# Loading each weight piece of a mixture-of-experts encoder in two halves, and freeing it in halves

### What is the reference?

```python
for i in range(DEPTH):                      # DEPTH = 2
    if i % 2 == 0:
        x = x + diff_attention(rms_norm(x, attn_norm[j]), diff_w_in[j], ..., diff_w_out[j], ...)
    else:
        x = x + conformer_conv(rms_norm(x, conv_norm[j]), conv_w_in[j], ..., conv_w_out[j], ...)
    x = x + hier_moe(rms_norm(x, ffn_norm[i]), ..., moe_w_gate[i], moe_w_up[i], moe_w_down[i])

# in hier_moe: t is 256 x 1024, w_gate[e] and w_up[e] 1024 x 512, w_down[e] 512 x 1024
for e in range(N_EXPERTS):                  # 32
    hid = jax.nn.silu(t @ w_gate[e]) * (t @ w_up[e])
    y = y + combine[:, e:e + 1] * (hid @ w_down[e])
```

### Which lines change?

Each piece is loaded by two transfers of 1 MB. For expert pieces (two-dimensional sources, 128 rows of 16 KB) they are the two column halves of every row, 8 KB each. For each half SyncE waits until the half in the same place has been read: the gate, up and down products signal `piece_used` after the first half of their blocks c (or f), and again after the last. For attention and convolution pieces there are two transfers as well, but one wait, and their products raise `piece_used` by two at the end; the lengths of their runs in HBM stay. A place is full when its semaphore has risen by 32 instead of 16, and all other waits on `piece_used` are rescaled. Products still wait for whole pieces.

```diff
@@ load
-                if not isinstance(place, int) or place >= RING:
-                    sp.wait_ge(piece_used, place - RING + 1)
-                sp.dma_start(ring[slot][:], src).then_inc(arrived[slot], 16)
+                later = not isinstance(place, int) or place >= RING
+                if len(src.shape) == 2:
+
+                    for half in range(2):
+                        if later:
+                            sp.wait_ge(piece_used, 2 * place - 2 * RING + 1 + half)
+                        cols = slice(2048 * half, 2048 * (half + 1))
+                        sp.dma_start(ring[slot][:, cols], src[:, cols]).then_inc(arrived[slot], 16)
+                else:
+                    if later:
+                        sp.wait_ge(piece_used, 2 * place - 2 * RING + 2)
+                    n = src.shape[1] // 2
+                    for half in range(2):
+                        sp.dma_start(ring[slot][:, 2048 * half:2048 * (half + 1)],
+                                     src[:, n * half:n * (half + 1)]).then_inc(arrived[slot], 16)
@@ has_arrived
-            eng.wait_ge(arrived[place % RING], 16 * (place // RING + lap + 1))
+            eng.wait_ge(arrived[place % RING], 32 * (place // RING + lap + 1))
@@ up (gate and up products of an expert)
-                    mm.then_inc(piece_used, 1)
+                        if c in (KC // 2 - 1, KC - 1):
+                            mm.then_inc(piece_used, 1)
@@ down
-                    mm.then_inc(piece_used, 1)
+                        if f in (FC // 2 - 1, FC - 1):
+                            mm.then_inc(piece_used, 1)
@@ silu (ScalarE), as an example of the other waits
-                    act.wait_ge(piece_used, up_at(l, e) + 1)
+                    act.wait_ge(piece_used, 2 * up_at(l, e) + 2)
...
```

More of the change, by code:

```diff
@@ L463, in attention @@
                                        start=(c == 0), stop=(c == KC - 1))
-                    mm.then_inc(A["qkv"] if n % 2 == 0 else piece_used, 1)
+                    mm.then_inc(*((A["qkv"], 1) if n % 2 == 0 else (piece_used, 2)))
                     for k in turned_beside(n):
@@ L486, in out_product @@
                     if 3 in pieces and (half, t) != (0, 0):
-                        mm.then_inc(piece_used if t == 1 else A["first_tile"], 1)
+                        mm.then_inc(*((piece_used, 2) if t == 1 else (A["first_tile"], 1)))
                 for j in range(len(ROUNDS), UNITS + LAG):
@@ L545, in convolution @@
                         if j == 3:
-                            mm.then_inc(piece_used, 1)
+                            mm.then_inc(piece_used, 2)
                         elif gate:
@@ L569, in convolution @@
                 packed_taps(PE_CONV[1])
-                add_to_mean(5).then_inc(piece_used, 2)
+                add_to_mean(5).then_inc(piece_used, 4)
                 for j in PE_CONV:
@@ L893, in attention @@
                     else:
-                        act.wait_ge(piece_used, ATT_BASE + n // 2 + 1)
+                        act.wait_ge(piece_used, 2 * (ATT_BASE + n // 2 + 1))
                     at = IN_ORDER[n // 2] * 512
@@ L927, in sigmoid @@
                     if j == 3:
-                        act.wait_ge(piece_used, CONV_BASE + 2)
+                        act.wait_ge(piece_used, 2 * (CONV_BASE + 2))
                     else:
@@ L1020, in down_out @@
                 def down_out(e, odd):
-                    act.wait_ge(piece_used, down_at(l, e) + 1)
+                    act.wait_ge(piece_used, 2 * down_at(l, e) + 2)
                     for hf in range(2):
@@ L1117, in join @@
                     else:
-                        dve.wait_ge(piece_used, pieces)
+                        dve.wait_ge(piece_used, 2 * pieces)
                     for n in range(2):
```

### What does the profiler show before the change?

The page is one execution under the profiler, slowest core; times in us unless marked ns, Lnnn a source line. Parts: engine busy times, 40 slices in busy tenths (PEclk is TensorE's granted clock), DMA queues, the critical chain, the costliest instruction groups (busy, mean ns, idle before and its releaser), DMA issues.

```text
span 1225.2 us, 19277 instructions
## 1 busy us (share of the span) xinstructions
PE 1162.3 (95%) x8020; PEld 659.9 (54%) x8020; DVE 300.5 (25%) x776; ACT 261.2 (21%) x609; POOL 48.7 (4%) x51
## 2 busy tenths in 40 slices
PE   6998999999999999899989999999999999999898
PEld 3445557555555544444448855655555555544443
DVE  3455353111111111111128953411111111111111
ACT  2257420111111111111123661111111111111111
POOL 0000000020000000000002810000000000000000
PEclk9999999999999999999999999999999999999999
DMA  9893026999999999999999333599999999999996
GB/s 336 275 347 138 31 107 263 416 415 408 428 427 429 428 428 428 429 428 431 428 400 414 143 138 137 184 420 422 428 426 427 429 428 428 428 428 428 428 428 263
DMA packets 54595, 436.57 MB, mean 356 GB/s; under 512 B 16273, under 2 KB 16625, under 8 KB 29969
## 3 DMA queue, kind: packets, MB, share of 16 engines
q1 hardware_dynamic: 53296, 434.10, 85.7%
q10 hardware_dynamic: 576, 1.05, 0.2%
q0 software_dynamic: 672, 0.71, 0.2%
HBM read 434.79 MB, written 1.05 MB: 356 GB/s over the span
## 4 chain that ended last, share of the span: by engine, by line
PE 75%; DMA 20%; ACT 2%; DVE 1%; issue 1%; SPq 0%; ACTq 0%; DVEq 0%
PE psum L666 28%; DMA ring<-in_moe_w_up 19%; PE psum L697 13%; PE psum L708 8%; PE psum L462 6%; PE psum L543 5%; PE psum L482 2%; PE psum L653 2%; PE psum L588 2%; PE psum L676 2%; DMA ring<-in_diff_w_in 1%; PE psum L372 1%; PE psum L610 1%; PE psum L389 1%; PE psum L528 1%
## 5 line engine op out<-in xcount | busy, mean ns | idle before, releaser
L666 PE MATMUL psum<-ring,scratch 128*64 128x256 f32 x4096 | 476.5, 381 | 22.4 <-DMA ring<-in_moe_w_gate 13.7
L666 PEld LDWEIGHTS psum<-ring,scratch 128*64 128x64 f32 x4096 | 285.4, 137 | 192.1 <-issue 52.7
L697 PE MATMUL psum<-ring,scratch 128*64 128x512 f32 x1024 | 231.4, 593 | 9.7 <-DMA ring<-in_moe_w_down 8.1
L1442 DVE TENSOR_TENSOR scratch<-scratch,psum 128x256 f32<-128x256 f32 x64 | 38.5, 602 | 514.0 <-ACT scratch L1013 514.0
L697 PEld LDWEIGHTS psum<-ring,scratch 128*64 128x64 f32 x1024 | 73.0, 137 | 131.5 <-issue 122.0
L1024 ACT ACTIVATE scratch<-psum 64x512 f32<-64x512 f32 x128 | 75.7, 592 | 312.7 <-PE psum L697 311.2
L708 PE MATMUL psum<-scratch,router_w 128*128 128x512 f32 x256 | 118.4, 605 | 2.8 <-ACT scratch L1024 2.8
L462 PE MATMUL psum<-ring,hT 128*128 128x512 f32 x192 | 86.8, 604 | 0.9 <-DMA ring<-in_diff_w_in 0.9
L1017 ACT ACTIVATE scratch<-psum 128x256 f32<-128x256 f32 x64 | 24.6, 384 | 261.4 <-PE psum L676 261.4
L708 PEld LDWEIGHTS psum<-scratch,router_w 128*128 128x128 f32 x256 | 46.0, 189 | 62.0 <-issue 62.0
L1013 ACT ACTIVATE scratch<-psum 128x256 f32<-128x256 f32 x64 | 24.6, 384 | 189.2 <-PE psum L666 189.2
(11 more groups left out here) (187 smaller groups left out, 646.2 us busy)
## 6 DMA issues: line engine op xcount, KB each, us to landing
ring<-in_moe_w_gate SPq DMA_DIRECT2D x64, 2048.0 KB, 26.5
ring<-in_moe_w_up SPq DMA_DIRECT2D x64, 2048.0 KB, 27.8
ring<-in_moe_w_down SPq DMA_DIRECT2D x64, 2048.0 KB, 28.3
ring<-in_diff_w_in SPq DMA_DIRECT2D x6, 2048.0 KB, 19.6
ring<-in_conv_w_in SPq DMA_DIRECT2D x4, 2048.0 KB, 31.2
ring<-in_diff_w_out SPq DMA_DIRECT2D x2, 2048.0 KB, 16.1
ring<-in_conv_w_out SPq DMA_DIRECT2D x2, 2048.0 KB, 21.2
x<-in_x SPq DMA_DIRECT2D x2, 512.0 KB, 4.8
```

Of the source, the lines that this page charges most:

```text
L666: mm = pe.matmul(psum[hf * SLOTS:(hf + 1) * SLOTS, bank, col:col + 256], rows_in[:, c, :], w[:, c, hf * 256:(hf + 1) * 256], start=(c == 0 ...
L697: mm = pe.matmul(psum[hf * SLOTS:(hf + 1) * SLOTS, 5, :], moe["hidT"][:, f, :], w[:, f, hf * 512:(hf + 1) * 512], start=(f == 0), stop=(f ...
L1442: V.tensor_tensor(moe["hid"].rearrange("q c k -> q k c"), moe["silu"].rearrange("q (k c) -> q k c", c=FC), psum[:, bank, 256:512].rearrang ...
```

### How fast was the old version?

| What | us |
| --- | --- |
| median of 3 runs (1222.34 to 1225.95) | 1222.57 |
| the profiled execution, its own time | 1227.01 |
| its span | 1225.2 |
| TensorE busy | 1162.3 (95%) |
| VectorE busy | 300.5 (25%) |
| ScalarE busy | 261.2 (21%) |
| loads issued by SyncE | 434.10 MB, 85.7% of the span of 16 DMA engines |

### Faster or slower?

Run time went up by 0.85%.

| What | before | after |
| --- | --- | --- |
| median of 6 runs each | 1223.28 us (1221.66 to 1225.95) | 1234.29 us (1230.38 to 1238.65) |
| ratio | | 1.0085, 95% interval 1.0061 to 1.0109 |
| span of the profiled execution | 1225.2 us | 1233.0 us |
| TensorE busy | 1162.3 us | 1161.5 us |
| packets of the loads' queue | 53,296 | 81,168 |

The account below looks back on a forecast made before the run. The weight stream was taken to bound both expert layers. From 1222.6 us, 5 us gained at the restarts and 12 us lost to shorter packets gave 1229.6, taken as 1229 us, between 1217 and 1236; slower by over 0.3% had chance 0.55.

Parts of the forecast that it names:

- The slower stream: Expert weight loads after each restart: eight more packets per engine at 8.7 ns, 0.07 us a piece, 12 us over 174 pieces.
- The gain at the restart: Where each expert layer's stream restarts after a full ring: earlier halves fill gaps, 2.5 us by 210 us, about 5 us altogether.
- The second completion: In the weight loads: a second completion for each transfer may add 1 us.
- The sum: Whole kernel: 1222.6 - 5 + 12 = 1229.6 us, taken as 1229.0 since the 4 KB rate came from a mixed stretch.
- The rival that 8 KB rows move as fast as those of 16 KB: Expert stream: a limit of its own, only the earlier restart left, 1217.6 us; faster by over 0.3% had chance 0.28.

### Why was the prediction right on the slowdown, and where a step missed?

**The main cause.** It is the length of the packets that made the kernel slower. From some 50 us after their start both expert layers run at the speed of the weight stream. Rows of 8 KB instead of 16 KB put 8 more data packets on each of the 16 engines for a piece of 2 MB, each with about 9.7 ns beside its bytes (0.0775 us over 8), and a piece takes 4.973 us instead of 4.896. This is shown from both sides. With the packets alone cut in half (one transfer, one wait for each piece, but two stretches of 8 KB in HBM) the kernel took 1235.15 us, 1.0117 times the kernel before (1.0082 to 1.0152), with 4.972 us a piece. With the transfers alone doubled (rows of 16 KB, even and odd partitions) it took 1225.76 us, 1.0023 times (1.0004 to 1.0042), with 4.898 us a piece. Giving back early isn't what costs either: with both halves waiting for the whole place the kernel took 1233.75 us, 4.973 us a piece. Quarters, with rows of 4 KB, took 5.120 us a piece and 1262.25 us. The Trainium skill, page "DMA: Bandwidth & Descriptors", section "Measured (HBM→SBUF, 128 partitions, SWDGE, issued from GpSimd)", gives about 10.5 ns for each of the 64 packets of a 4 KB transfer issued from GpSimd. The 9.3 to 9.7 ns here, beside the bytes and for loads issued by SyncE, are a little less.

**The slower stream: right, in kind and nearly in size.** The forecast took a fixed time of 8.7 ns for each packet from stretches with rows of 2 and 16 KB, found 4 KB close to it, and made 0.07 us a piece and 12 us of it, all on the path. Measured were 0.0775 us a piece, 13.5 us over 174 pieces, of which the two expert layers show 11.5 us (457.9 - 453.2 and 456.1 - 449.3). Less reaches the end than was lost, most likely because not all 87 pieces of a layer are held by the stream: for the first 50 us after the restart it waits for places (17.97 MB landed in the kernel before, 17.92 in the one with halves and one wait), about nine pieces, and the last few land while TensorE is still busy with those before.

**The gain at the restart: wrong in size, and this is the step that failed.** Forecast was that early halves fill the gaps of the restart, for a lead of 2.5 us by 22 us after the first expert product (210 us) that is kept to the layer's end, 5 us in both layers. The early half does go out early: 1.98 us after the first expert product, where it was 3.71. After 6 us the stream is 0.56 MB ahead (0.90 against 0.34), 1.3 us of loading. But the lead doesn't grow from there: by 22 us it is 0.32 MB (6.56 against 6.24), 0.8 us where 2.5 were forecast. Over the 16 us between, the stream moved 307 to 389 GB/s and not its steady 421. The second half of a piece still goes out only when the whole place is free, 3.7 us after the first product for the first piece as before; how much of the shortfall this makes isn't shown.

What the step also left out is that the ring is full again later. The place into which a gate piece goes at 233.46 us in the kernel before comes back 9.6 us behind the one before it, twice the 4.9 us that a piece takes to load, and a stream that is ahead waits there: with halves only in the first four refills of each layer its share fell to 0.86 in a window of 4 us. In layer 0 of that kernel the lead was 0.26 MB at 22 us and gone 50 us after the first product (17.99 MB against 17.97); in layer 1 0.19 MB were left. It took 0.9985 of the time before (0.9969 to 1.0002), which is 1.8 us less where 5 were expected, and can't be told from nothing.

With halves all through, the same place is half given back earlier, and 0.50 MB of lead over the kernel with halves and one wait is left at 50 us (18.42 against 17.92), 1.2 us at 421 GB/s. Even this is not seen in the layers: 457.9 and 456.1 us against 458.2 and 455.8, medians 1234.29 against 1233.75. Where the last microsecond goes was not settled; one profile of each doesn't resolve it.

**The second completion: it was put at up to 1 us, outside the sum, and is nothing in the stream.** Two transfers with rows of 16 KB took 4.898 us a piece against 4.896. That kernel's median was 2 us above the kernel before (1.0023 times, 1.0004 to 1.0042), and where those 2 us lie was not found. The Trainium skill, page "DMA: Bandwidth & Descriptors", section "Anatomy of one DMA — SWDGE (gpsimd) path", calls the semaphore write itself essentially free; the 0.002 us a piece here agree.

**The sum.** -5 + 12 gave 1229.6 us, and the median is 1234.3: a gain of about 0 to 2 us for 5, and a loss of 11.5 to 13.5 for 12. The 4.7 us by which the sum is too low are mostly the gain that didn't come. The rival that 8 KB rows move as fast as those of 16 KB, for 1217.6 us, is ruled out by 422 against 428 GB/s.

### What carries over to other kernels?

Where the DMA engines are busy all the time, count the packets: each cost 9.3 to 9.7 ns here on its engine beside its bytes, so 8 KB rows moved 1.5% less than 16 KB rows and 4 KB rows 4.4% less (2.10 MB in 4.973 and 5.120 us against 4.896, or 421.7 and 409.6 against 428.3 GB/s). Cut a transfer so that its rows stay whole, and over partitions that are spread, or don't cut it. When a place is freed in halves its second half comes back no earlier, so read from windows what the stream really gains at the restart. A lead won where a ring was full is kept only if the ring isn't full again before the loading becomes the limit: follow the give-backs as far as that point before counting the gain.

### What did the runs show of the hardware beyond that?

A transfer to 64 partitions side by side ran at half the rate. Pieces cut into partitions 0 to 63 and 64 to 127 moved at 217 GB/s with the engines at a share of 1.01, and the kernel took 2042.88 us; cut into even and odd partitions, also 64 in a transfer, they moved at 428. The Trainium skill, page "DMA: Bandwidth & Descriptors", section "The descriptor swizzle", lists, for a transfer to 128 partitions, engines 0 to 7 with the partitions below 64 and the even ports, and engines 8 to 15 with the others and the odd ones. That 64 neighbouring partitions reach only half of the ports would fit 217 GB/s, half of the 428 and a little over; it wasn't tested by itself. The Trainium skill, same page, section "🎯 Rules for kernel authors", advises one transfer for 128 partitions instead of two halves, since they serialize on the same engines. Halves that only took turns at the rate of the whole would still have moved 428 GB/s; measured were 217.

SyncE's issues can block, and it isn't the number of transfers that sets when. In the steady stream the kernel before issues a transfer in 0.33 us. In the changed kernel two issues take up to 8.29 us:

```profile
1150.03 2.49 SPq L281 DMA_DIRECT2D ring<-in_moe_w_down  x2
1152.72 8.29 SPq L281 DMA_DIRECT2D ring<-in_moe_w_up  x2
```

With one transfer of 2 MB in rows of 8 KB an issue takes 4.4 to 4.5 us in the middle and up to 10.7. With two transfers of 1 MB in rows of 16 KB (even and odd partitions) it takes 0.5 us in the middle, though these transfers are as many as in the changed kernel.

How many transfers are under way can be estimated from their time from issue to landing in the chain of waits, over the time that the stream takes for one. Blocked are 11 of 1 MB in rows of 8 KB (27.2 / 2.49), 7 of 2 MB in rows of 8 KB (32.7 / 4.97) and 12 of 512 KB in rows of 4 KB (15.9 / 1.28). Not blocked are 8 of 2 MB (40.3 / 4.90) and 16 of 1 MB (39.7 / 2.45), both in rows of 16 KB. In data packets on each engine that is about 87, 105 and 99 where issues block and 66 and 65 where they don't, so a bound on packets would fit these five. It doesn't fit the attention's first pieces in rows of 2 KB, which land 19.6 us after their issue, some 230 packets at 84.2 ns each (2 KB on one of 16 engines at 389 GB/s together); what the bound counts stays open. It costs the stream nothing here, as the engines' busy share stays at 1.01.
